# A mixture of experts whose fifth-rank expert runs last and is sent to its tokens by one-hot products

### What does this kernel compute?

```python
combine = jnp.sum(jax.nn.one_hot(idx, N_EXPERTS, dtype=F32) * gate[..., None], axis=1)
g = jnp.einsum("td,edf->tef", t, w_gate)          # d = 1024, f = 512
u = jnp.einsum("td,edf->tef", t, w_up)
a = jax.nn.silu(g) * u * combine[..., None].astype(g.dtype)
out = jnp.einsum("tef,efd->td", a, w_down)
...
x = x + gate2 * routed_moe(h2, w_router, router_bias, w_gate, w_up, w_down)
...
y = rmsnorm(x, final_norm_w)
```

### What was edited?

Rank 5 takes the fifteenth place and is the loop's; rank 4 is the last of all, behind the loop, in code of its own. Rank 7 moves into the place that rank 4 had. The final expert's four units are made without stores: their activations are gathered in `last_aT`, the down products are made for all 128 rows at once, in two halves of 512 columns, and VectorE scales them into `last_out`. A one-hot matrix `last_hot` (slot row by token, built during the fourth unit) sends them to their tokens in ten products, one for each token tile and half, which VectorE adds to x1. The slot rows of the final tile in HBM are cleared, so that the gathers read zeros there. The gathers are issued once the loop's rows are stored; all five tiles' gathered rows are added by VectorE. The tokens of the final tile are turned and copied ahead of the loop.

```diff
-RUN_ORDER = (0, 6, 2, 12, 1, 13, 3, 14, 4, 15, 7, 8, 9, 10, 11, 5)
-LOOP_RANK = RUN_ORDER[-1]
+RUN_ORDER = (0, 6, 2, 12, 1, 13, 3, 14, 7, 15, 8, 9, 10, 11, 5, 4)
+NL, NF = E - 2, E - 1
+LOOP_RANK, FINAL_RANK = RUN_ORDER[NL], RUN_ORDER[NF]
...
-UNFILLED += [(t * P, (t + 1) * P) for t in range(MAIN_TILES, MAX_TILES)]
+UNFILLED += [(t * P, (t + 1) * P) for t in (FINAL_TILE, *range(MAIN_TILES, MAX_TILES))]
...
+            e = sp.value_load(ri[0:1, FINAL_RANK:FINAL_RANK + 1], min_val=0, max_val=E - 1)
+            for c in range(6):
+                m = 6 * NF + c
+                slot_free(m)
+                sp.dma_start(slots_[m % NSLOT], w_exp[e, c]).then_inc(s_ch[m % NSLOT], 16)
...
+            pe.wait_ge(s_xg[FB], 16 * ((NQT + 1) // 2 + 1))
+            pe.wait_ge(s_xgT, 2 * (NQT + 1))
+            turn_tokens(FB, 4)
...
-                pe.wait_ge(s_xgT, i * 2 + 2 * (NQT + 1))
+                pe.wait_ge(s_xgT, i * 2 + 2 * (NQT + 2))
...
+            for w in range(4):
+                v = NV + w
+                pe.wait_ge(s_ac, k_loop * 4 + (v - 1))
+                for c in range(4):
...
+                    mm = gate_up(v, c, FB, w, m % NSLOT)
+                    if c == 3:
+                        mm.then_inc(s_gu, 1)
+                    if c == 1 and w >= 1:
+                        pe.wait_ge(s_ac, k_loop * 4 + v)
+                        pe.wait_ge(s_aT, k_loop * 4 + (v - 1))
+                        turn_act(v - 1)
...
+            for h in range(2):
+                for c in range(2):
...
+                    for kk in range(2):
+                        fb = 2 * c + kk
+                        mm = pe.matmul(psb[6 + h][:, :], last_aT[:, fb, :], w[:, kk, h * 512:(h + 1) * 512],
+                                       start=(fb == 0), stop=(fb == FT - 1))
+                mm.then_inc(s_dn, 1)
...
-            pe.wait_ge(s_yg[0], 32)
-            for j, banks in SUMMED.items():
-                for c, b in enumerate(banks):
-                    pe.matmul(psb[b][:, :], ident, x1[:, j, c * 512:(c + 1) * 512], start=True, stop=False,
-                              skip_group_check=True)
...
+            for h in range(2):
+                pe.wait_ge(s_yo, k_loop * 4 + (NV + 1 + h))
+                for j in range(NJ):
+                    if h == 1 and j >= 3:
+                        pe.wait_ge(s_fin, j - 2)
+                    pe.matmul(psb[LAST_BANKS[h][j]][:, :], last_hot[:, j, :], last_out[:, h * 512:(h + 1) * 512],
+                              start=True, stop=True).then_inc(s_fp, 1)
...
             act.wait_ge(s_yo, NV)
             t, size = TILES[NQT - 1]
             store(slice(t * P, t * P + size * TU), (NQT - 1) % 2, size)
+            act.wait_ge(s_xtp, NQT + 2)
+            copy_tokens(FB, 4)
...
+            def add_rows(j):
+                dve.wait_ge(s_yg[j], 32)
+                for a in range(2):
+                    step(tt(x1[:, j, :], x1[:, j, :], ygb[:, a * NJ + j, :], ALU.add))
+
+            def last_half(h):
+                dve.wait_ge(s_dn, k_loop * 4 + (NV + 1 + h))
+                cols = slice(h * 512, (h + 1) * 512)
+                tt(last_out[:, cols], psb[6 + h][:, :], g2_lat[:, cols], ALU.mult).then_inc(s_yo, 1)
+
+            def add_last(h, j):
+                dve.wait_ge(s_fp, h * NJ + j + 1)
+                cols = slice(h * 512, (h + 1) * 512)
+                tt(x1[:, j, cols], x1[:, j, cols], psb[LAST_BANKS[h][j]][:, :], ALU.add).then_inc(s_fin, 1)
...
+            for w in range(4):
+                v = NV + w
+                dve.wait_ge(s_sg, k_loop * 4 + (v + 1))
+                dve.wait_ge(s_at, k_loop * 4 + (v - 1))
+                activate(v)
+                if w == 2:
+                    add_rows(0)
+            add_rows(1)
+            add_rows(2)
+            dve.wait_ge(s_yst[FB], 64 * (NQT - NQT // 2))
+            last_half(0)
+            add_rows(3)
+            last_half(1)
+            add_rows(4)
+            for j in range(NJ):
+                add_last(0, j)
+            for j in range(NJ):
+                add_last(1, j)
+                if j >= 2:
+                    final_norm(j - 2)
```

More of the change, by code:

```diff
@@ L75, in moe_tiles @@
             size = min(left, 4)
-            if n < E - 1:
+            if n < NL:
                 units += [(n, len(tiles), u) for u in range(size)]
@@ L83 @@
 TILES, UNITS = moe_tiles()
-NQT = len(TILES) - 1
+NQT = len(TILES) - 2
 NV = len(UNITS)
-LOOP_SLOT = 6 * (E - 1) % NSLOT
+LOOP_SLOT = 6 * NL % NSLOT
+FINAL_TILE = TILES[NQT + 1][0]
 UNFILLED = [(t * P + size * TU, (t + 1) * P) for t, size in TILES if size < 4]
-UNFILLED += [(t * P, (t + 1) * P) for t in range(MAIN_TILES, MAX_TILES)]
+UNFILLED += [(t * P, (t + 1) * P) for t in (FINAL_TILE, *range(MAIN_TILES, MAX_TILES))]
 FIRST_V = [next((v for v in range(NV) if UNITS[v][0] == n), NV) for n in range(E)]
@@ L93 @@
 WBUFS = 6
-SUMMED = {1: (0, 1), 3: (4, 5)}
+LAST_BANKS = ((2, 3, 5, 0, 1), (4, 6, 7, 2, 3))
 ADA_AT = (3, 4, 5, 6, 7, 8, 9, 10)
@@ L476, in trunk_kernel @@
         here = bf_[:, 2400:2408].rearrange("p (n u) -> p n u", n=2)
+        FB = (NQT + 1) % 2
+        last_aT = zf[:, (1 - FB) * D:(1 - FB) * D + 512].rearrange("p (f t) -> p f t", f=FT)
+        last_out = (zf[:, 4 * D:5 * D], btf[:, 0:D])[FB]
+        last_w = bf_[:, 896:898]
+        last_pos = bf_[:, 904:904 + NJ]
+        g2_ctx, g2_lat = uf[:, 4 * D:5 * D], hf[:, 4 * D:5 * D]
         fnrow = gtf[:, 0:D]
@@ L485, in trunk_kernel @@
         rw_a, rw_b = dtf[:, 0:768], ring[:, 2, :]
+        last_hot = dtf[:, 0:TOK].rearrange("p (j t) -> p j t", j=NJ)
         n_sh, n_ex = rw_a[:, 0:80], rw_a[:, 80:160]
@@ L580, in _ @@
             sp.wait_ge(s_pos, 2)
-            for n in range(1, E - 1):
+            for n in range(1, NL):
                 e = sp.value_load(ri[0:1, RUN_ORDER[n]:RUN_ORDER[n] + 1], min_val=0, max_val=E - 1)
@@ L1109, in _ @@
                         unit_turn(v - 1)
-                if v == LAST_V[E - 3]:
-                    pe.wait_ge(s_rel, 3 * (E - 3) + 2)
-                    pe.wait_ge(s_dn, FIRST_V[E - 3])
+                if v == LAST_V[NL - 2]:
+                    pe.wait_ge(s_rel, 3 * (NL - 2) + 2)
+                    pe.wait_ge(s_dn, FIRST_V[NL - 2])
                     pe.sem_inc(s_lrel, 1)
@@ L1131, in _ @@
                         if w == 0:
-                            m = 6 * (E - 1) + c
+                            m = 6 * NL + c
                             pe.wait_ge(s_ch[LOOP_SLOT + c], i * 16 + 16 * (m // NSLOT + 1))
@@ L1145, in _ @@
                             if w == 1:
-                                m = 6 * (E - 1) + 4 + c
+                                m = 6 * NL + 4 + c
                                 pe.wait_ge(s_ch[LOOP_SLOT + 4 + c], i * 16 + 16 * (m // NSLOT + 1))
@@ L1162, in _ @@
                 pe.sem_inc(s_lrel, 1)
-            pe.wait_ge(s_slot, 1)
-            pe.wait_ge(s_yg[0], 32)
-            for j, banks in SUMMED.items():
-                for c, b in enumerate(banks):
-                    pe.matmul(psb[b][:, :], ident, x1[:, j, c * 512:(c + 1) * 512], start=True, stop=False,
-                              skip_group_check=True)
[L1170 to L1176, removed]
+            for w in range(4):
+                v = NV + w
+                pe.wait_ge(s_ac, k_loop * 4 + (v - 1))
+                for c in range(4):
+                    m = 6 * NF + c
+                    if w == 0:
+                        pe.wait_ge(s_ch[m % NSLOT], 16 * (m // NSLOT + 1))
+                    mm = gate_up(v, c, FB, w, m % NSLOT)
[5 more added lines that the diff above has]
+                        turn_act(v - 1)
@@ new lines, in _ @@
+            pe.wait_ge(s_ac, k_loop * 4 + (NV + 4))
+            pe.wait_ge(s_aT, k_loop * 4 + (NV + 3))
+            turn_act(NV + 3)
+            pe.wait_ge(s_aT, k_loop * 4 + (NV + 4))
+            pe.wait_ge(s_yo, k_loop * 4 + NV)
+            for h in range(2):
+                for c in range(2):
+                    m = 6 * NF + 4 + c
+                    if h == 0:
+                        pe.wait_ge(s_ch[m % NSLOT], 16 * (m // NSLOT + 1))
+                    w = slots_[m % NSLOT].rearrange("p (k d) -> p k d", k=2)
+                    for kk in range(2):
[3 more added lines that the diff above has]
+                mm.then_inc(s_dn, 1)
@@ new lines, in _ @@
+            pe.wait_ge(s_slot, 1)
+            pe.wait_ge(s_xgT, k_loop * 2 + 2 * (NQT + 2))
+            for h in range(2):
[5 more added lines that the diff above has]
+                              start=True, stop=True).then_inc(s_fp, 1)
@@ L1467, in _ @@
                 silu_gate(v)
+                if v == 2:
+                    act.wait_ge(s_h2s[0], 48)
+                    act.dma_start(g2_ctx, ada_rows[3, 0:1].to_broadcast([P, D])).then_inc(s_wr, 16)
+                    act.dma_start(g2_lat, ada_rows[3, 1:2].to_broadcast([P, D])).then_inc(s_wr, 16)
                 if v >= 2 and UNITS[v - 2][2] == TILES[UNITS[v - 2][1]][1] - 1:
```

(45 more changed lines are left out.)

### What did one profiled run look like?

The page is one execution under the profiler, slowest core; times in us unless marked ns, Lnnn a source line. Parts: engine busy times, 40 slices in busy tenths (PEclk is TensorE's granted clock), DMA queues, the critical chain, the costliest instruction groups (busy, mean ns, idle before and its releaser), DMA issues.

```text
span 918.0 us, 18471 instructions
## 1 busy us (share of the span) xinstructions
PE 829.9 (90%) x7790; PEld 484.7 (53%) x7790; DVE 419.5 (46%) x821; ACT 201.9 (22%) x534; POOL 223.8 (24%) x255
## 2 busy tenths in 40 slices
PE   0899889999799999989999982999998999999945
PEld 0767667777544555544444431555554555555522
DVE  1553335965583687763232448422231322322225
ACT  4421002233314545420001202011110111111113
POOL 0149999950242433310000000100000000000021
PEclk9999999999999999999999995999999999999987
DMA  9954754687320000485000005799999999998336
GB/s 350 409 216 152 297 206 173 207 246 297 127 57 1 0 1 1 178 332 206 23 1 23 24 23 172 269 402 412 397 404 418 369 397 395 399 410 332 99 97 271
DMA packets 42665, 201.80 MB, mean 220 GB/s; under 512 B 7455, under 2 KB 16983, under 8 KB 25431
## 3 DMA queue, kind: packets, MB, share of 16 engines
q1 hardware_dynamic: 22032, 162.84, 44.7%
q0 software_dynamic: 6224, 22.55, 7.3%
q10 hardware_dynamic: 14327, 15.23, 5.3%
HBM read 175.80 MB, written 22.18 MB: 216 GB/s over the span
## 4 chain that ended last, share of the span: by engine, by line
PE 80%; DVE 10%; DMA 7%; issue 1%; ACT 1%; SPq 0%; ACTq 0%; POOL 0%; DVEq 0%; POOLq 0%
PE bank L1050 19%; PE bank L917 14%; PE bank L691 14%; PE bank L1063 9%; PE bank L783 8%; DMA yT<-w_late 2%; PE bank L608 2%; DMA slot_out<-yT 2%; PE bank L1040 2%; PE bank L882 1%; PE bank L1055 1%; DVE ex L1880 1%; PE bank L892 1%; DMA ex<-x 1%; PE bank L869 1%
## 5 line engine op out<-in xcount | busy, mean ns | idle before, releaser
L2180 DVE TENSOR_TENSOR bcT<-bcT,bank 128x128 f32<-128x128 f32 x51 | 14.6, 287 | 164.5 <-ACT bcT L1443 164.5
L1050 PE MATMUL bank<-ex,yT 128*32 128x256 f32 x1216 | 74.5, 387 | 1.2 <-ACT yT L1453 1.2
L1050 PE MATMUL bank<-ring,yT 128*32 128x256 f32 x1248 | 75.1, 381 | 0.0
L783 PE MATMUL bank<-ring,hT 128*128 128x512 f32 x160 | 73.4, 593 | 0.1
L1643 POOL DMA_INDIRECT yT<-h_dram,token_of x16 | 15.5, 969 | 234.6 <-PE bank L1040 218.7
L917 PE MATMUL bank<-ring,yT 128*128 128x512 f32 x160 | 70.9, 593 | 0.8 <-DVE yT L1941 0.8
L691 PE MATMUL bank<-hT,ring 128*128 128x320 f32 x240 | 69.6, 433 | 1.5 <-DVE hT L1717 1.4
L1635 POOL TENSOR_TENSOR ex<-ex,dts 128x512 f32<-128x512 f32 x40 | 45.2, 1132 | 83.2 <-ACT ex L1351 83.2
L1351 ACT ACTIVATE ex<-bank,dts 128x128 f32<-128x128 f32 x160 | 45.4, 370 | 49.1 <-PE bank L869 49.1
L691 PEld LDWEIGHTS bank<-hT,ring 128*128 128x128 f32 x240 | 45.1, 190 | 20.3 <-DVE hT L1717 1.6
L1050 PEld LDWEIGHTS bank<-ex,yT 128*32 128x32 f32 x1216 | 37.3, 111 | 27.1 <-issue 2.0
(11 more groups left out here) (334 smaller groups left out, 1415.8 us busy)
## 6 DMA issues: line engine op xcount, KB each, us to landing
ex<-w_exp SPq DMA_DIRECT2D x36, 1024.0 KB, 19.1
ring<-w_exp SPq DMA_DIRECT2D x36, 1024.0 KB, 17.1
ring<-w_ring SPq DMA_DIRECT2D x13, 2048.0 KB, 13.2
yT<-w_late SPq DMA_DIRECT2D x16, 1024.0 KB, 6.4
hT<-w_exp SPq DMA_DIRECT2D x12, 1024.0 KB, 16.4
uT<-w_exp SPq DMA_DIRECT2D x12, 1024.0 KB, 18.6
slot_out<-ex POOLq DMA_DIRECT2D x13, 512.0 KB, 20.0
ex<-x SPq DMA_DIRECT2D x5, 512.0 KB, 8.4
```

The costliest lines, as they stand in the source:

```text
L783: mm = pe.matmul(z_bank(jg)[:, :], hT[:, k, j * P:(j + 1) * P], w[:, k, :], start=(k == 0), stop=(k == KT - 1), skip_group_check=True)
L1050: mm = pe.matmul(psb[v % 2][g * TU:(g + 1) * TU, 0:256], xgT[b][:, k, u * TU:(u + 1) * TU], w[:, kk, g, :], start=(k == 0), stop=(k == KT ...
L2180: tt(ab[v % 2], sg[v % 2], psb[v % 2][:, P:2 * P], ALU.mult).then_inc(s_ac, 1)
```

### How long did it take before?

| | before |
|---|---|
| median of 3 runs | 922.52 us (921.93 to 927.43) |
| profiled execution: time, span | 920.49 us, 918.0 us |
| mean granted TensorE clock | 0.972 |
| TensorE busy (matmul) | 829.9 us, 90% |
| VectorE busy | 419.5 us, 46% |
| ScalarE busy | 201.9 us, 22% |
| GpSimd busy | 223.8 us, 24% |
| chain that ended last | PE 80%, DVE 10%, DMA 7% |

### Did it help?

The kernel now needs 1.0% less time.

The changed kernel takes 915.18 us (914.78 to 915.43, 4 runs), the kernel before 923.62 us (921.93 to 927.43, 4 runs). The ratio is 0.9897 with a 95% interval of 0.9871 to 0.9923: about 1% faster, 8.4 us by the medians and 9.5 us by the ratio.

What follows compares the result with a forecast made beforehand. TensorE was taken to bound the experts, and VectorE the end once the gathered rows arrive. The terms -22.3 + 3.1 + 9.4 gave -9.8 us, with 912.8 us predicted, range 907.5 to 919.

Steps and rivals of the forecast that it cites:

- four units less ahead of the loop: Ahead of the loop, TensorE at 5.58 us per unit of 32 rows: four units taken out, -22.3 us.
- The wait for the final tile's tokens ahead of the loop: At the loop's start, TensorE waits for ScalarE's token copy, which stands behind a store: +3.1 us.
- the store's issue: On ScalarE's queue ahead of the final tile's token copy: issuing the store takes 2.73 us.
- The new tail: From the loop expert's end near 863 to the span's end near 908.3: 45 us, the old 36, so +9.4.
- VectorE was to be done with the gathered rows: Behind the loop: rows arrive from 875 to 888, five pairs of sums take 2.48 us each, VectorE free at about 891.
- The final expert's eight down products: Behind the loop, after the final expert's activation: eight 128x512 products on TensorE take 7 us, ending at 886.
- The weights' lead: Expert weight transfers run ahead of TensorE, so none is late though a three-unit expert replaces a four-unit one.
- The way to 925 us: The shorter expert in eighth place eats the weights' lead; TensorE waits 6 us for each of two experts, costing 12 us.

### Why was the prediction right, and where its terms missed?

The main cause of the gain is that the store and the gather of the other experts' rows no longer leave TensorE idle: 11.8 us passed between the last scaled rows and the first sum of gathered rows before, and the change puts the final expert's products over them. With the changed kernel altered only so that the gathers begin after the final expert's gate and up products (and tile 0's sums with them), the time went from 915.2 to 923.8 us, a ratio of 0.9997 to the kernel before. That is the whole gain. The store and the gathers themselves became no shorter (the first rows are summed 13.2 us behind the loop's last product), and they stay on the chain that ended last, up to 20.2 us behind that product; the gain is that products run beside them.

The forecast was 912.8 us, in a range of 907.5 to 919, against 915.18 measured; the gain was put at 9.8 us and came out at 8.4 by the medians, 9.5 by the ratio. In a second comparison the medians were 8.7 us apart. Point by point:

- TensorE bounds the experts at 5.58 us a unit, so four units less ahead of the loop are 22.3 us. The unit is still 5.58 us, but the stretch from the first expert's first product to the last one ahead of the loop fell from 285.4 to 266.5 us only, 19.0 less. One turn of tokens left the stretch too, 1.0 us, so 4.4 us are missing. This is the step that missed: it took the rest of the stretch as unchanged. In the profile 1.0 us of it are the slower first products of the first expert (6.19 and not 5.21), 0.8 a longer stand near 706 us, and 2.5 the slow products after that stand. Part of it is chance: in five profiles of the changed kernel and of variants that leave this stretch alone it was 264.2 to 266.5 us, so that 2.0 to 4.5 us are missing against 285.3 and 285.4 in two profiles of the old code.
- The wait for the final tile's tokens ahead of the loop was put at 3.1 us; from the last unit's last product to the loop's first one it is 3.2 us, a turn of 1.0 us and a stand of 2.2. That the two agree is luck in part: the store's issue, put at 2.73 us, took 1.76, and the forecast had no turn here. With ScalarE's copy moved ahead of its store the stand was 0.96 us, and one run took 913.97 us.
- The new tail, from the loop's last product to the end, was put at 45 us and measured 45.6 and 44.6 in two profiles (the old one 35.9). VectorE was to be done with the gathered rows 28 us behind the loop's last product and was so 29.0 us behind it; its last wait for such rows ended 20.2 us behind it, and it is the limit from there, as forecast: with one pair of its sums left out, 2.5 us of work, one run took 912.96 us, 2.2 less, and the chain that ended last went over to TensorE's products. TensorE is thus 1 to 2 us behind, an estimate from the tail of that kernel, 43.3 us, against the 44.6 and 45.6. By the Trainium skill, "VectorE: DVE Perf Modes", section "What auto-detection actually checks", a sum of two tensors gains a faster mode only from 16-bit data. The trace agrees as far as it goes: each float32 sum over 1,024 columns took 1.24 us.
- The final expert's eight down products were put at 7 us and took 7.13; the ten one-hot products took 8.75 us, beside VectorE's sums of gathered rows.
- The weights' lead was taken as enough for the new order. It is: the kernel before with the new order alone took 923.68 us, ratio 0.9984 (0.9961 to 1.0008), and TensorE waited for no expert weights. The way to 925 us did not occur.

So the mechanism was right and the tail right to within a microsecond; what missed is the piece of work ahead, where the same products and waits did not repeat to the microsecond.

### What carries over to other kernels?

When the last store, a gather and the sums end a kernel with the matmul engine idle, hold back one independent piece of matmul work whose result can stay on the chip, and run it there. Here the 11.8 us in which TensorE stood idle went to products, and the cost is another engine's serial tail, which must be added up first, since it keeps part of the gain (45.6 us behind the loop in place of 35.9, for 22.3 us of units moved). Once it is there, the engine that adds sets the end, and one pair of sums left out is worth 2.2 us (one run). Mind what stands ahead of a store or a copy in the same queue: with a token copy behind a store's issue TensorE stood 1.25 us longer, and 1 MB of loads ahead of a store cost 12 us.

### What did the runs show of the hardware that was not expected?

- Two broadcast loads of 0.5 MB, moved to stand on ScalarE's queue just ahead of a store: the last part of the store took 24.6 us to land, where the same store took 16.2 to 16.4 at most in four profiles with the loads elsewhere, and the kernel took 926.9 us, 12 us more than with the loads 142 us earlier (914.9), where the trace shows no cost of them. The Trainium skill, "DMA: Bandwidth & Descriptors", section "Queues, rings and completion order", says that each DMA engine consumes a queue's descriptors in ring order and takes turns between queues. The trace agrees with it, since the store came late only where loads of its own queue stood ahead; which turns the weights took meanwhile no run here shows.
- A short stand of TensorE can cost nearly as much again behind it. Near 706 us, at a tile of a single unit, TensorE waits for VectorE, and VectorE for a store to land. There both profiles of the old code show a stand of 2.8 us and 1.93 us for the next 32 records; six profiles of the new code and its variants show stands of 3.0 to 3.7 us and 2.8 to 3.6 us for those records. The granted clock from 680 to 720 us was 1.00 in both of the old code and 0.91 to 0.96 in those six, so TensorE was at 1.2 and not 2.4 GHz for a part of it. What makes the stand longer in the new code stays open; moving the gate rows' loads out of the way left it at 3.12 us, against 2.96 with them there. The length of the stand is not all of it: ahead of the loop, stands of 2.21 us were followed by 1.93 us for 32 records in one profile of the changed kernel and by 3.38 in another.
- With the gathers held back behind the final expert's gate and up products, the one-hot products came out of a wait of 8.42 us and took 11.78 us for 20 records and not 8.75. Nearly none of it reached the end: VectorE's gathered rows and sums were later still, and its next eight sums took 5.10 us in place of 4.87.
